# Moving the attention steps earlier and the projection steps later in the mixer's interleaved order

### Which function is being tuned?

```python
qa, ka, va, qkvb, zb, ab, bb, ga, gb = split_columns(h @ w_in)      # the projections
oa = swa_prompt(qa, ka, va, attn_sinks)                             # branch A: attention over a window of 128, with sinks
xb = silu(conv4(qkvb)); qb, kb, vb = split(xb)                      # branch B: causal convolution of width 4
qb, kb = l2_normalize(qb) * B_KEY_DIM ** -0.5, l2_normalize(kb)
# gated DeltaNet in chunks of 64 tokens:
decay = exp(gc_i - gc_j); a = I + strict_lower((k_beta @ k.T) * decay)
k_cum, v_u = triangular_solve(a, [k_beta * exp(gc), v * beta])
def step(s, chunk):                                                 # one chunk after another
    v_new = v_u - k_cum @ s
    o = q_dec @ s + qk @ v_new
    s = s * g_tot + k_dec.T @ v_new
ob = rms_norm(ob, dn_out_norm) * silu(zb)
m = (sigmoid(ga) * (oa @ w_branch_a) + sigmoid(gb) * (ob @ w_branch_b)) @ w_out
```

### What does the change do?

`mixer_plan` no longer calls `weave` per period; it gives each step the position d + shift + (i + 0.5) / n and sorts the whole list by it. The shift is -0.07 of a period for attention and +0.03 for projections, 0 for preparation, scan and the decode tile's steps. The number of steps and what each does stay the same.

```diff
+SHIFT = {'attention': -0.07, 'project': 0.03}
...
+    at = []
     for d in range(-1, 16):
         lists = []
         if d >= 0:
-            lists.append([('D', s, d) for s in SCAN])
+            lists.append(('scan', [('D', s, d) for s in SCAN]))
         if d + 1 == SAMPLE:
-            lists.append([('D', s, SAMPLE) for s in sample])
+            lists.append(('sample', [('D', s, SAMPLE) for s in sample]))
         else:
-            lists += [[('D', s, d + 1) for s in PREP], [('D', s, d + 1) for s in ATT]]
+            lists += [('prep', [('D', s, d + 1) for s in PREP]), ('attention', [('D', s, d + 1) for s in ATT])]
         if d in parts:
-            lists.append(parts[d])
-        plan += weave(*lists)
+            lists.append(('project', parts[d]))
+        for n, (kind, x) in enumerate(lists):
+            at += [(d + SHIFT.get(kind, 0.0) + (i + 0.5) / len(x), d, n, v) for i, v in enumerate(x)]
+    plan += [v for _, _, _, v in sorted(at, key=lambda y: y[:3])]
```

### What does the profiler show before the change?

The page is one execution under the profiler, slowest core; times in us unless marked ns, Lnnn a source line. Parts: engine busy times, 40 slices in busy tenths (PEclk is TensorE's granted clock), DMA queues, the critical chain, the costliest instruction groups (busy, mean ns, idle before and its releaser), DMA issues.

```text
span 2243.5 us, 38291 instructions; the slowest of 8 cores (2216.8 to 2243.5 us)
## 1 busy us (share of the span) xinstructions
PE 1912.2 (85%) x14255; PEld 1056.0 (47%) x14255; DVE 787.9 (35%) x1413; ACT 765.7 (34%) x1564; POOL 402.5 (18%) x460
## 2 busy tenths in 40 slices
PE   4979978999868888788898873879987999989998
PEld 2434453444425556555567752344433444544443
DVE  2123223142244564564645542322333132232311
ACT  1122233131255455456555530243452221222211
POOL 1010000010112212212232234222332010100101
PEclk9989988999979899899998875889998999989999
DMA  8942042035200000000013075741377520220201
GB/s 155 193 111 71 10 116 85 10 102 125 82 24 23 6 7 30 6 7 15 7 25 24 12 128 153 169 134 43 132 177 162 122 94 1 76 76 1 94 1 57
DMA packets 66012, 160.55 MB, mean 72 GB/s; under 512 B 15395, under 2 KB 33315, under 8 KB 60806
## 3 DMA queue, kind: packets, MB, share of 16 engines
q1 hardware_dynamic: 48886, 107.12, 14.8%
q0 software_dynamic: 16944, 50.97, 13.6%
HBM read 168.37 MB, written 42.65 MB: 94 GB/s over the span
## 4 chain that ended last, share of the span: by engine, by line
PE 70%; DVE 8%; issue 7%; ACT 6%; DMA 5%; POOL 2%; another core or an unknown queue 1%; DVEq 0%; SPq 0%; ACTq 0%; POOLq 0%
PE ps L509 15%; PE ps L512 14%; PE ps L529 13%; PE ps L948 5%; PE ps L598 5%; PE ps L955 2%; PE ps L981 2%; DVE acc L1405 2%; PE ps L757 2%; ACT P L1197 1%; DVE nmax L1538 1%; PE ps L787 1%; PE ps L762 1%; DMA Xn<-x_p 1%; DMA Xr<-x_p 1%
## 5 line engine op out<-in xcount | busy, mean ns | idle before, releaser
L509 PE MATMUL ps<-hT,wup 128*128 128x512 bf16 (+1 forms) x1760 | 372.9, 357 | 32.6 <-DVE hT L1293 20.2
L512 PE MATMUL ps<-hT,wup 128*128 128x512 bf16 (+1 forms) x1760 | 366.3, 352 | 0.0
L529 PE MATMUL ps<-wdn,actT 128*128 128x512 bf16 x1496 | 330.7, 381 | 24.8 <-DMA wdn<-w_down 14.7
L1343 DVE TENSOR_TENSOR actT<-ps,sg 128x512 bf16<-128x512 f32 (+1 forms) x220 | 134.3, 612 | 538.0 <-PE ps L512 498.6
L1684 POOL TENSOR_TENSOR Xr<-Xr,tmp 128x1024 f32<-128x1024 f32 x51 | 119.5, 2344 | 1081.0 <-DVE tmp L1330 1039.4
L1048 ACT ACTIVATE sg<-ps 128x512 bf16<-128x512 f32 (+1 forms) x220 | 117.1, 533 | 501.8 <-PE ps L509 482.0
L509 PEld LDWEIGHTS ps<-hT,wup 128*128 128x128 bf16 x1760 | 163.0, 100 | 204.3 <-issue 44.9
L512 PEld LDWEIGHTS ps<-hT,wup 128*128 128x128 bf16 x1760 | 163.0, 100 | 171.6 <-issue 9.7
L529 PEld LDWEIGHTS ps<-wdn,actT 128*128 128x128 bf16 x1496 | 145.3, 98 | 201.6 <-issue 33.8
L598 PE MATMUL ps<-hB,wfm 128*128 128x512 bf16 (+1 forms) x840 | 188.5, 374 | 14.5 <-ACT acc L1095 5.8
L948 PE MATMUL ps<-hC,wgate 128*128 128x512 bf16 (+1 forms) x640 | 134.9, 355 | 18.6 <-DVE sga L1605 9.4
(11 more groups left out here) (256 smaller groups left out, 2464.0 us busy)
## 6 DMA issues: line engine op xcount, KB each, us to landing
wup<-w_up POOLq DMA_DIRECT2D x22, 1024.0 KB, 17.9
x_d<-Xr SPq DMA_DIRECT2D x34, 512.0 KB, 3.9
Xr<-x_d SPq DMA_DIRECT2D x34, 512.0 KB, 3.6
Xn<-x_d SPq DMA_DIRECT2D x17, 512.0 KB, 5.0
Xn<-x_p SPq DMA_DIRECT2D x16, 512.0 KB, 6.3
Xr<-x_p SPq DMA_DIRECT2D x16, 512.0 KB, 4.3
y_p<-Xr SPq DMA_DIRECT2D x16, 512.0 KB, 2.7
wdn<-w_down POOLq DMA_DIRECT2D x4, 1536.0 KB, 47.7
```

The source lines that it names most:

```text
L509: x = e.matmul(bank(k, b, T), lhsT=k.wup[:, j, 0, c, :], rhs=k.hT[:, c, 0:T], start=(c == 0), stop=(c == 7))
L512: x = e.matmul(bank(k, b + 1, T), lhsT=k.wup[:, j, 1, c, :], rhs=k.hT[:, c, 0:T], start=(c == 0), stop=(c == 7))
L529: x = e.matmul(bank(k, b + hh), lhsT=k.actT[:, j, i * 128:(i + 1) * 128], rhs=k.wdn[:, j, hh * 512:(hh + 1) * 512], start=(j == 0), stop=( ...
L1343: e.tensor_tensor(out=k.actT[:, j, 0:T], in0=bank(k, (i % 3) * 2 + 1, T), in1=k.sg[i % 2][:, 0:T], op=ALU.mult).then_inc(*S['actT'].by(w, ...
```

### What were the times without the change?

| | before |
|---|---|
| time, median of 3 (lowest to highest) | 2236.1 us (2231.96 to 2238.93) |
| profiled execution: time, span of its slowest core (core 1) | 2245.01 us, 2243.5 us |
| spans of the 8 cores | 2216.8 to 2243.5 us |
| mean granted TensorE clock of the cores | 0.920 to 0.927 |
| PE, DVE, ACT, POOL busy over the span | 85%, 35%, 34%, 18% |
| PE busy from 700 to 1300 us (prompt tiles of the mixer) | 514.7 of 600 us |
| DVE, ACT, POOL busy in that stretch | 320.8, 321.0, 148.4 us |
| granted clock in that stretch, in windows of 60 us | 0.86 to 1.00 |
| chain that ended last | PE 70%, DVE 8%, issue 7%, ACT 6%, DMA 5% |

### What was expected?

The prediction took TensorE, the mixer's busiest engine, to lose time only in short waits for other engines. With 23 and 3 us removed and 17 added, 9 us less gave 2227 us, range 2209 to 2243 us.

### What happened to the run time?

The kernel now needs 1.1% less time.

| | before | after |
|---|---|---|
| time, median of 5 runs (lowest) | 2238.57 us (2231.96) | 2216.98 us (2212.55) |
| ratio, 95% interval | | 0.9893 (0.9876 to 0.9911) |
| profiled execution: time, span of its slowest core | 2245.01, 2243.5 us (core 1) | 2215.59, 2214.1 us (core 6) |
| spans of the 8 cores | 2216.8 to 2243.5 us | 2192.2 to 2214.1 us |
| core 1: first to last decay step (`dec` of tile 0 to `dec` of the decode tile) | 621.2 us | 594.5 us |

The kernel is 1.07% faster.

What follows compares the result with a forecast made beforehand.

Steps and rivals of the forecast that it cites:

- The main cause: On TensorE, at the transposes of P: earlier scores remove two thirds of 31.1 us of waits for the exponentials, 20 us.
- no work is added or removed, so only these waits can change: In the mixer: only TensorE's short waits for other engines can change; no size was given for its busy time.
- the sum: Over TensorE's waits in the mixer: 23 and 3 us removed, 17 us added, 9 us less.
- The cover: Between a0 and b0: dec, sx and p0 replace kkt, p1 and s1; dec lasts over 2 us longer than kkt and s1.
- The price at `ntr`: At the transposes of N: without p2 and a0 in front, waits for Nn grow about 0.8 us per tile, 13 us.
- kdec: At l1, the preparation's first level: p2 now hides its wait, about 3 us less.
- Pw: In front of l2: one more step, a1, takes perhaps 3 us of the 12.7 us of waits.
- Later reads: Later reads of the same list, such as the decay's exponentials behind those of a0, cost some 4 us.

### Why was the prediction right about the way and wrong about the size?

Forecast were 2227 us, 9 us less, from waits alone; measured were 2216.98 us and a ratio of 0.9893, 24 us less.

**The main cause holds.** TensorE works through one fixed list, and in it the transposes of P stood too close behind the scores that they need, with a row maximum and the exponentials in between on other engines. In the stretch of the mixer's prompt tiles the waits for the exponentials fell from 32.0 to 10.1 us, where 20 us less were forecast, and that stretch went from 621.2 to 594.5 us, which is the whole gain. Two kernels show that the distance between scores and transposes is a cause: with only one projection step per period moved in between the first scores and their transposes, the ratio was 0.9918; with the transposes moved right behind their scores, the waits for P were 100.4 us and the kernel took 1.0378 times as long.

**The step that failed is "no work is added or removed, so only these waits can change".** TensorE's idle time fell by 12.3 us, close to the 9 us of the sum. Its busy time fell by 14.4 us, about as much again, and the sum had no term for that. It has three parts.

- 1.4 us are no gain: the scores of the first tile moved out of the stretch.
- The clock. A matmul's busy time depends on the granted clock: eight transposes took 0.61 us at the full 2.4 GHz and 1.01 us at the half level of 1.2 GHz, which was granted (0.50) right behind a wait of 3.21 us. TensorE was busy at the half level for 98.8 us before and 86.8 us after, which is worth at most 6.0 us on core 1, and 1.1 to 10.3 us over the eight cores (estimates: half of the busy time at that level). In other orders it weighs more: up to 15.0 of the 19.0 us gained with the one projection step moved, up to 10.5 of the 17.6 us lost with the third projection step put in front of the transposes of N, and up to 35.1 of the 85.2 us lost with 100.4 us of waits for P.
- Some 7 us on core 1, whose cause stays open. In part it may be that small matmuls of the scan and of the preparation, each of 64 rows, became neighbours: they start in between each other in 27 scan steps after and in 6 before. Part of each wait also lies under the modelled end of the matmul in front of it and counts as busy. No run isolates either.

The Trainium skill says in "Perfetto Trace Analysis", section Identifying the Most-Contended Engine, that the share of time in which matmuls are busy does not tell how close TensorE is to its roofline. The trace agrees in so far as the busy share of the stretch rose only from 86% to 87% while the same matmuls went through in 4% less time.

**The cover was mis-sized too.** The prediction says that on TensorE `dec` lasts over 2 us longer than `kkt` and `s1` together. By the rows it is 1.4 us (3.04 us from the start of `dec` at 1090.25 to the next step, against 0.53 and 1.09 us), and 1.9 us with `sx`, 0.44 us. It sufficed all the same, because the first transposes had been late by 18.7 us in 16 tiles, 1.2 us in each.

**The projections' 0.03 was left out.** The prediction reckoned with the new place of the first projection step, p0, but inside a step from the first scores to their transposes that it credited to attention. The parts run alone: with the projections moved 0.9924 and waits for P of 19.7 us, with attention moved 0.995 and 5.6 us. In the stretch they give 18 and 15 us (medians of the cores) and together 26 us. In part this is because they cover the same wait in front of the first transposes, whose delays of 18.7 us fall to 6.5 and to 1.5 us.

**The price at `ntr` was too high, and its premise was wrong.** Forecast were 13 us, 0.8 us in each of 16 tiles, since the third projection step, p2, and the scores no longer stood in front of `ntr`, the transposes of N. In a period of nine projection steps p2 stood behind `ntr` already, as the order printed with the diff shows; the row on which it rested was from a period of ten. Measured were 9.2 us more (4.6 to 13.8), in five waits, two of 3.57 us, in one of which VectorE had stood at a convolution tap for 3.27 us before it came to Nn. When p2 was really put in front of `ntr` everywhere, the waits for Nn fell by 5.5 us, but the next step of the same chain waited 13.6 us more for kdec, and the ratio went from 0.9893 to 0.9968.

**Small terms.** Pw was forecast 3 us lower and came 1.9 us higher; kdec 3 us lower and came 0.5 us lower. Later reads were put at 4 us; S, Ptw and EG came to 7.8 us (4.0, 2.3 and 1.5). Not seen were the relief for Oz, 4.1 us, for sqb, 2.9 us, for WT in front of the decay step, 2.6 us, and that the second transposes gain as well (delays of 17.9 us before, 10.7 us after). These misses nearly cancel, so that the sum over the waits came out near the truth is in part luck.

**What the name of the releaser does not say.** After the result the first theory was that earlier scores alone would do. With the scores alone moved, every wait for P was gone and the ratio was 0.9999: 11.4 us and 9.4 us of waits stood in front of the scores instead, for the copy and the division that free their PSUM banks, and 11.3 us for Ptw. So fewer waits for P are not by themselves the gain. In these runs a wait in the ring went away without a new one where work of others came into the link that was short of it and no other link got shorter: a projection step does this, and so does moving attention as a whole, which brings `dec` in between and leaves the distance from one tile's attention to the next tile's scores nearly as it was (waits in front of the scores: 0.8 us after the whole change).

### What carries over to other kernels?

Where every engine follows one fixed order, count what stands between a step and the step that needs it, for each link of the chain up to where it closes through its buffers, and do it for each kind of period apart. Lengthen the link that waits with independent work from outside the chain; here moving one end of the link only handed the wait to the next one. When the order changes on TensorE, add a term for its busy time, through its clock and through what can lie side by side; here it was as large as the one for the waits. Compare the length of the stretch, between markers that have the same work between them, and not its list of waits.

### What did the runs show of the hardware that was not expected?

- The sum of idle time does not fix the granted clock. With 87.2, 81.7, 81.0 and 75.6 us of idle time in the stretch (scores alone, first projection step alone, third projection step in front, whole change) it was 0.92, 0.94, 0.90 and 0.92. What differs is the order, and so where the waits lie; which of them bring the clock down was not isolated.
- In the profiled run of one and the same program the stretch has two lengths: 617 or 621 us before on the cores of one chip, 591 or 594 us after. They go with the clock: the half level lasts 95.6 to 99.0 us on the cores of 617 us and 105.8 us on those of 621 us, 88.7 us on the cores of 591 us and 99.0 us on those of 594 us. Differences of 3 to 4 us between cores thus say nothing of a kernel.
- Small matmuls of two steps in a row, each of 64 rows, start in between each other in the trace (0.02 us apart in the rows above), while the transposes of 128 rows behind a step of 64 rows never did so in the 15 tiles before.
